# First keys by halves in a new stage order, and a sample's pooling additions on GpSimd

### Which function is being tuned?

```python
def _layer(x, cond, attend, ...):
    sa, ca, ga, sf, cf, gf = _modulation(cond, w_mod, b_mod)     # silu(cond) @ w_mod + b_mod, six vectors of 1024
    h = _rms(x, norm_mix_g) * (1 + ca) + sa
    p, q, k, v, gp, gn = split(h @ w_in)                         # p, q, k, v of 512; gp, gn of 1024
    q, k = _rms(heads(q), q_norm_g), _rms(heads(k), k_norm_g)
    na = attend(q, k, v)                                         # prompt: dense; sample: window 8 x 16 and 512 cached keys
    # pooling: 4 groups of 128 channels, windows 2, 4, 8, 16
    pooled = [window_mean(p_g, w) - p_g for w in (2, 4, 8, 16)]
    pool = concat([pooled_g @ w_pool_g]) * s_pool
    x = x + ga * ((sigmoid(gp) * (pool @ w_pool_proj) + sigmoid(gn) * (na @ w_na_proj)) @ w_o)
    h = _rms(x, norm_ffn_g) * (1 + cf) + sf
    return x + gf * _conv_ffn(h, w_up, conv_w, conv_b, w_down), k, v
```

### Which lines change?

In the head, the modulation units are loaded and used in the order 0, 2, 1, 3 (shift and scale of features 0 to 511, then of 512 to 1023), the scale vector is built by halves, and the first keys are multiplied in two halves, each when its half of the transposed rows is scaled. Taking transposes out of PSUM (`TE`) and taking transposed keys out (`KE`) are steps of their own, apart from `T` and `K3`; group 1 transposes into four banks. In the sample's attention, the additions of the sample's four pooling chains go from VectorE to GpSimd, one step of a chain behind each attention step; the pooling map of the sample (`XS`) is split from that of the prompt (`X`) and comes at output columns 3 to 6; the two gate rows (`ROW`) come at output columns 4 and 5, where they came at 2 and 3. `loads` is unchanged.

```diff
@@ _kv_plan
-    out = N(0, 1) + R(0, 1) + X(0, 1) + N(2, 3) + R(2, 3) + X(2, 3) + T(0, 0, 1, 2, 3) + [("MOD", 3)]
-    out += N(4, 5) + R(4, 5) + X(4, 5) + N(6, 7) + R(6, 7) + X(6, 7) + K(0) + K(1) + KR(0) + K(2) + KR(1) + T(1, 0) + K(3) + KR(2) + T(1, 1) + KR(3) + T(1, 2, 3) + K3(0)
-    out += K(4) + K3(1) + K(5) + KR(4) + K(6) + KR(5) + N(8) + K(7) + KR(6) + V(0) + KR(7) + N(9) + R(8, 9) + K3(2) + V(1) + X(8) + K3(3) + X(9) + V(2) + N(10) + K3(4) + V(3) + N(11)
-    out += R(10, 11) + K3(5) + X(10) + T(2, 0) + V(4) + X(11) + T(2, 1) + N(12) + K3(6) + V(5) + T(2, 2) + N(13) + R(12, 13) + K3(7) + X(12) + V(6) + T(2, 3) + V(7) + X(13)
+    out = N(0, 1) + R(0, 1) + X(0, 1) + MOD(0) + N(2, 3) + R(2, 3) + X(2, 3) + T(0, 0, 1, 2, 3) + MOD(2) + TE(0, 0, 1) + KH(0, 0) + MOD(1, 3) + TE(0, 2, 3) + KH(0, 1)
+    out += N(4) + K(0) + N(5) + R(4, 5) + X(4, 5) + K(1) + N(6, 7) + R(6, 7) + X(6, 7) + KR(0) + T(1, 0, 1, 2, 3) + K(2) + TE(1, 0, 1) + KR(1) + TE(1, 2, 3)
+    out += K(3) + KR(2) + KH(1, 0) + K3(0) + KH(1, 1) + N(8) + KR(3) + KE(0) + N(9) + K(4) + R(8, 9) + X(8) + K(5) + KR(4) + K(6) + X(9) + KR(5) + K(7) + KR(6)
+    out += K3(1) + V(0) + KE(1) + KR(7) + N(10) + K3(2) + V(1) + KE(2) + N(11) + R(10, 11) + K3(3) + X(10) + V(2) + KE(3) + K3(4) + V(3) + KE(4) + T(2, 0) + TE(2, 0) + X(11)
+    out += N(12) + K3(5) + V(4) + KE(5) + T(2, 1) + TE(2, 1) + N(13) + K3(6) + V(5) + R(12, 13) + KE(6) + T(2, 2) + TE(2, 2) + X(12) + K3(7) + V(6) + KE(7) + T(2, 3) + TE(2, 3) + X(13) + V(7)
@@ _q_plan
-    chain = [s for k in POOLS for s in _chain_plan(*k)]
+    chain = [s for k in POOLS[0:4] for s in _chain_plan(*k)]
@@ _sample_plan
-        if oc in (2, 3):
-            dense.append(("ROW", oc - 2))
+        if oc in (4, 5):
+            dense.append(("ROW", oc - 4))
+        if oc in (3, 4, 5, 6):
+            dense.append(("XS", oc - 3))
...
+    schain = [s for k in POOLS[4:8] for s in _chain_plan(*k)]
     for i, s in enumerate(steps):
         out.append(("AS", s))
         out += chain[:2]
         chain = chain[2:]
+        if not chain:
+            out += schain[:1]
+            schain = schain[1:]
@@ banks
-    banks = Turns(mod=one(0, 1, 2, 3), t0=one(4, 5, 6, 7), ...
+    banks = Turns(mod=one(0, 1, 4, 5), t0=one(4, 5, 6, 7), ...
@@ pool_engine
-        for c, u in ((0, None), (1, 0), (2, None), (3, 1), (None, 2), (None, 3)):
...
+        x_load(0)
+        x_load(1)
+        mod_unit(0, 0)
+        x_load(2)
+        x_load(3)
+        mod_unit(2, 2)
+        k_half(0)
+        mod_unit(1, 1)
+        mod_unit(3, 3)
+        k_half(1)
         for c in range(4, 8):
             x_load(c)
...
         for step, k in s_plan:
             if step == "U":
                 by_name[k[0]](*k[1:])
+            elif step == "C" and k[0] == "s":
+                kind, g, n = k
+                a, b = (T1, T2) if n % 2 else (T2, T1)
+                if n == 0:
+                    e.wait_ge(*at("pool.out", ("s", g - 1) if g else ("p", 3)))
+                    e.wait_ge(*at("PS.ev", g))
+                    e.tensor_tensor(out=b[:, 1:530], in0=pT_s[:, g, 0:529], in1=pT_s[:, g, 1:530], op=ALU.add).then_inc(*inc("pool.a", k))
+                else:
+                    d = 1 << n
+                    e.wait_ge(*at("pool.a", (kind, g, n - 1)))
+                    e.tensor_tensor(out=b[:, d:531 - d], in0=a[:, d // 2:531 - d - d // 2], in1=a[:, d + d // 2:531 - d // 2], op=ALU.add).then_inc(*inc("pool.a", k))
@@ pe_engine
-        for u in (0, 1, 2):
-            mod_feat(u, "mod")
...
-                norm_tr(c[0], c[1], "t0" if c[0] == 0 else "tr")
+                norm_tr(c[0], c[1], "t0" if c[0] < 2 else "tr")
...
-            elif step == "X":
-                e.wait_ge(*at("pool.out", ("p", k)))
-                e.wait_ge(*at("pool.out", ("s", k)))
+            elif step in ("X", "XS"):
+                e.wait_ge(*at("pool.out", ("p" if step == "X" else "s", k)))
                 e.wait_ge(*at("tables2"))
-                for t in range(4):
+                for t in ((0, 1) if step == "X" else (2, 3)):
@@ dve_engine
+            elif step == "MOD":
+                mod_add(c)
+                if c >= 2:
+                    h = c - 2
+                    f = slice(4 * h, 4 * h + 4)
+                    e.wait_ge(*at("mod.add", c))
+                    for cond in range(2):
+                        ts(G1F[:, cond, f], modF[:, cond, 8 + 4 * h:12 + 4 * h], 1.0, ALU.add).then_inc(*inc("mod.G11", (h, cond)))
+                        e.wait_ge(*at("mod.G11", (h, cond)))
+                        i = tt(G1F[:, cond, f], G1F[:, cond, f], cvec[:, f], ALU.mult)
+                    i.then_inc(*inc("mod.G1", h))
```

More of the change, by code:

```diff
@@ L71, in _kv_plan @@
     N, X, T = (lambda *cs: [("N", c) for c in cs]), (lambda *cs: [("X", c) for c in cs]), (lambda g, *i: [("T", (g, k)) for k in i])
-    K, KR, K3, V = (lambda c: [("K", c)]), (lambda c: [("KR", c)]), (lambda c: [("K3", c)]), (lambda c: [("V", c)])
+    TE, MOD, KH = (lambda g, *i: [("TE", (g, k)) for k in i]), (lambda *us: [("MOD", u) for u in us]), (lambda g, h: [("KH", (g, h))])
+    K, KR, K3, KE, V = (lambda *cs: [("K", c) for c in cs]), (lambda *cs: [("KR", c) for c in cs]), (lambda c: [("K3", c)]), (lambda c: [("KE", c)]), (lambda c: [("V", c)])
@@ L78, in _kv_plan @@
     for g in (2, 3, 4):
-        nxt = [("T", (g + 1, i)) for i in range(4)] if g < 4 else [None] * 4
+        nxt = [T(g + 1, i) + TE(g + 1, i) for i in range(4)] if g < 4 else [[]] * 4
         s = 3 * (g - 2)
         more = [N(14), N(15) + R(14, 15) + X(14), X(15) + N(16), R(16, 16) + X(16)] if g == 2 else [[]] * 4
-        out += [("KS", (g, 0))] + more[0] + [("KS", (g, 1))] + [("R1", (g, 0)), nxt[0], ("VS", s), nxt[1]] + more[1] + [
-                ("KS", (g, 2)), ("R1", (g, 1)), nxt[2], ("VS", s + 1), nxt[3]] + more[2] + [
+        out += [("KS", (g, 0))] + more[0] + [("KS", (g, 1))] + [("R1", (g, 0))] + nxt[0] + [("VS", s)] + nxt[1] + more[1] + [
+                ("KS", (g, 2)), ("R1", (g, 1))] + nxt[2] + [("VS", s + 1)] + nxt[3] + more[2] + [
@@ L84, in _kv_plan @@
                 ("KS", (g, 3)), ("R1", (g, 2)), ("VS", s + 2), ("R1", (g, 3))] + more[3]
-    return [s for s in out if s]
+    return out
 def _chain_plan(kind, g):
@@ L135, in _step_width @@
     return sum(n for _, _, _, n in TILES[t][k][2])
-COST = {"PB": 2, "PD": 2, "PA": 2, "PC": 2, "MB": 2, "MD": 2, "MA": 2, "MC": 2, "X": 3, "ROW": 8}
+COST = {"PB": 2, "PD": 2, "PA": 2, "PC": 2, "MB": 2, "MD": 2, "MA": 2, "MC": 2, "X": 2, "XS": 1, "ROW": 8}
 def _sample_plan(chain):
@@ L276, in _write_program @@
     T1, T2 = sb("T1", [128, 1088], F32, W + 58720), sb("T2", [128, 1088], F32, W + 63072)
-    raw = sb("raw", [128, 2, 257], F32, W + 57472)
+    raw = sb("raw", [128, 2, 576], F32, H0 + 16384 + 4 * 2304 + 1824)
     EB = sb("EB", [128, 2, 2 * EBW], BF16, W)
@@ L292, in _write_program @@
     one = lambda *bs: [(b,) for b in bs]
-    banks = Turns(mod=one(0, 1, 2, 3), t0=one(4, 5, 6, 7), main1=one(0, 1, 2, 3, 4), x5=one(5), tr=one(6, 7),
+    banks = Turns(mod=one(0, 1, 4, 5), t0=one(4, 5, 6, 7), main1=one(0, 1, 2, 3, 4), x5=one(5), tr=one(6, 7),
                   Q=one(2, 1, 0), R=one(6), PP=one(3), PS=[(0, 1), (2, 3)], S=[(4, 5)], O1=one(7), O2=[(6, 7)],
@@ L369, in x_load, with k_half @@
             e.dma_start(out=xat(c), in_=src).then_inc(*dma(xsem(c), c))
-        for c, u in ((0, None), (1, 0), (2, None), (3, 1), (None, 2), (None, 3)):
[L372 to L375, removed]
         ring.take("ring4", ("k",), (("KS.mm", (4, 3)),))
-        for half in range(2):
+        def k_half(half):
             e.dma_start(out=flat(R[4][:, 4 * half:4 * half + 4, :]), in_=w_in[2, :, 2048 * half:2048 * half + 2048]).then_inc(*dma("k%d" % half))
+        x_load(0)
[8 more added lines that the diff above has]
+        k_half(1)
         for c in range(4, 8):
@@ L590, in pe_engine @@
             elif step == "T":
-                norm_tr(c[0], c[1], "t0" if c[0] == 0 else "tr")
[L592 to L600, removed]
+                norm_tr(c[0], c[1], "t0" if c[0] < 2 else "tr")
+            elif step == "KH":
+                g, half = c
+                e.wait_ge(*at("hT.act", (g, 2 * half)))
+                e.wait_ge(*at("hT.dve", (g, 2 * half + 1)))
+                e.wait_ge(*at("k%d" % half))
+                for cc in range(4 * g, 4 * g + 4):
+                    key_mm(cc, half)
             elif step == "V":
@@ L884, in act_engine @@
                 rsqrt(st_x[:, a:b + 1], st_x[:, a:b + 1], eps1, "n", b)
-            elif step == "T" and hT_act(*c):
+            elif step == "TE" and hT_act(*c):
                 g, i = c
                 cond = 0 if g < 2 else 1
-                e.wait_ge(*at("mod.G1"))
+                e.wait_ge(*at("mod.G1", i // 2))
                 e.wait_ge(*at("n.tr", c))
@@ L904, in act_engine @@
                 rsqrt(st_k[:, c % 2, :], st_k[:, c % 2, :], eps1, "K", c)
-            elif step == "K3" and c % 2 == 0:
```

(25 more changed lines are left out.)

### What does the profiler show before the change?

One profiled execution on the slowest core, in us unless ns is written; L12 is line 12 of the kernel. 1 busy time (PEld: TensorE's weight loads), 2 busy tenths in 40 slices (PEclk: granted clock), 3 DMA queues, 4 the chain that ended last, 5 costly groups with the idle time before them and its releaser, 6 DMA issues.

```text
span 815.3 us, 14253 instructions; the slowest of 8 cores (809.7 to 815.3 us)
## 1 busy us (share of the span) xinstructions
PE 729.2 (89%) x4670; PEld 419.2 (51%) x4740; DVE 471.2 (58%) x712; ACT 362.4 (44%) x620; POOL 225.7 (28%) x248
## 2 busy tenths in 40 slices
PE   0356999997789999999898989999999999999997
PEld 0223455554445555565676456655555555544443
DVE  3045573468736755653535689888888888311112
ACT  3065355784464445422443664565565556100000
POOL 4124502420100010015252533443334444233320
PEclk9998899998899999999999999999999999999999
DMA  8998552397495775239629634722222222213111
GB/s 188 167 268 230 170 104 47 53 124 124 80 159 108 149 118 107 53 49 219 168 38 219 121 69 72 136 53 53 52 53 53 53 41 53 51 52 104 65 65 65
DMA packets 31146, 84.65 MB, mean 104 GB/s; under 512 B 7010, under 2 KB 16610, under 8 KB 25444
## 3 DMA queue, kind: packets, MB, share of 16 engines
q0 software_dynamic: 18432, 70.85, 46.3%
q1 hardware_dynamic: 12644, 12.89, 5.0%
HBM read 128.89 MB, written 10.49 MB: 171 GB/s over the span
## 4 chain that ended last, share of the span: by engine, by line
PE 78%; DMA 5%; issue 5%; DVE 5%; ACT 5%; POOL 2%; DVEq 0%; ACTq 0%; POOLq 0%
PE ps L841 17%; PE ps L860 14%; PE ps L845 9%; PE ps L752 6%; DMA sb_xin_b<-xp 5%; PE ps L778 4%; PE ps L765 3%; PE ps L804 3%; PE ps L641 2%; PE ps L716 2%; PE ps L619 2%; PE ps L630 2%; PE ps L731 2%; PE ps L605 2%; PE ps L695 1%
## 5 line engine op out<-in xcount | busy, mean ns | idle before, releaser
L1054 DVE SCALAR_TENSOR_TENSOR sb_tab<-ps,sb_cvec,sb_tab 128x510 f32<-128x510 f32 (+1 forms) x264 | 196.5, 749 | 30.6 <-ACT sb_tab L1038 12.2
L841 PE MATMUL ps<-sb_hT_p,sb_ring 128*128 128x512 bf16 x682 | 151.3, 379 | 1.8 <-DVE sb_tab L1054 0.6
L1038 ACT ACTIVATE sb_tab<-ps,sb_cvec 128x512 f32<-128x512 f32 x132 | 102.4, 777 | 94.5 <-PE ps L841 61.4
L506 POOL TENSOR_TENSOR sb_actT<-sb_tab 128x512 bf16<-128x512 f32 x66 | 84.0, 1272 | 147.7 <-ACT sb_tab L1019 147.7
L860 PE MATMUL ps<-sb_ring,sb_actT 128*128 128x512 bf16 x517 | 113.4, 379 | 0.6
L841 PEld LDWEIGHTS ps<-sb_hT_p,sb_ring 128*128 128x128 bf16 x704 | 68.6, 98 | 78.9 <-issue 0.8
L860 PEld LDWEIGHTS ps<-sb_ring,sb_actT 128*128 128x128 bf16 x528 | 51.7, 98 | 62.1
L845 PE MATMUL ps<-sb_hT_s,sb_ring 128*128 128x258 bf16 x704 | 81.0, 273 | 1.0 <-DVE sb_tab L1054 1.0
L845 PEld LDWEIGHTS ps<-sb_hT_s,sb_ring 128*128 128x128 bf16 x704 | 68.3, 97 | 14.7 <-issue 1.3
L1046 DVE TENSOR_TENSOR sb_ybuf<-ps,sb_GF 128x512 f32<-128x512 f32 x24 | 16.6, 692 | 93.3 <-PE ps L860 93.3
L962 ACT ACTIVATE sb_PT<-ps 128x514 bf16<-128x514 f32 (+1 forms) x72 | 44.3, 615 | 56.4 <-PE ps L716 55.8
(11 more groups left out here) (190 smaller groups left out, 1026.5 us busy)
## 6 DMA issues: line engine op xcount, KB each, us to landing
sb_ring<-w_mod POOLq DMA_DIRECT2D x12, 1024.0 KB, 12.3
sb_ring<-w_in POOLq DMA_DIRECT2D x11, 1024.0 KB, 16.3
sb_ring<-w_up POOLq DMA_DIRECT2D x11, 1024.0 KB, 9.9
sb_ring<-w_pn POOLq DMA_DIRECT2D x4, 1024.0 KB, 11.5
sb_xres_p<-xp POOLq DMA_DIRECT2D x8, 512.0 KB, 11.2
sb_ring<-w_down POOLq DMA_DIRECT2D x4, 1024.0 KB, 8.0
yp<-sb_ybuf SPq DMA_DIRECT2D x16, 256.0 KB, 2.0
sb_EB<-eb POOLq DMA_DIRECT2D x4, 708.0 KB, 12.2
```

The costliest lines, as they stand in the source:

```text
L506: e.tensor_tensor(out=dst, in0=tab[:, s, 0, :], in1=tab[:, s, 1, :], op=ALU.mult).then_inc(*inc("act.T", k))
L841: i = e.matmul(ps[:, b, :], lhsT=r[:, kc, o0:o0 + 128], rhs=hT_p[:, kc, t * 512:(t + 1) * 512], start=kc == 0, stop=kc == 7)
L1038: e.activation(out=dst, in_=src, func=AF.Identity, scale=cvc[:, ch, 1:2], bias=cvc[:, ch, 3:4]).then_inc(*inc("cv.%s0" % nm, k))
L1054: return e.scalar_tensor_tensor(out=out, in0=a, scalar=s, in1=b, op0=op0, op1=op1)
```

### How long did it take before?

| | before |
|---|---|
| time, median of 3 | 816.05 us (815.96 to 816.84) |
| profiled execution: time | 816.81 us |
| its span, slowest core (cores 809.7 to 815.3) | 815.3 us |
| TensorE busy | 729.2 us (89%) |
| VectorE, ScalarE, GpSimd busy | 471.2, 362.4, 225.7 us |
| TensorE busy, 0 to 60 us | 18.0 us |
| TensorE busy, 60 to 90 us | 21.1 of 30 us, clock 0.80 and 0.77 |
| TensorE busy, 115 to 210 us | 85.4 of 95 us |
| TensorE busy, 210 to 240 us | 23.6 of 30 us, clock 0.90 |
| TensorE busy, 240 to 400 us | 152.6 of 160 us |
| TensorE busy, from 470 us on | 336.9 us |

### What happened to the run time?

The kernel now needs 2.3% more time.

The changed kernel takes 834.67 us (median of 4, 834.1 to 835.88) beside 816.13 us (median of 4, 815.96 to 816.84): a ratio of 1.0227, 95% interval 1.021 to 1.0245, 18.5 us slower.

What follows compares the result with a forecast made beforehand. TensorE was taken to bound the kernel nearly everywhere, loads the head. 816.05 - 9 (head) - 2.5 (pooling) + 14 (12 stall, 2 lower clock) = 818.5 us, range 810.5 to 824.5.

Steps and rivals of the forecast that it cites:

- That TensorE would wait for the gate weights ahead of column 4, and by what chain: Sample's attention: weights of columns 4 and 5 load into the first gate row's buffer only after it, needed about 1.5 us later.
- The size of that wait, 12 us (9 to 16): Sample's attention, gate weights ahead of output column 4: 12 us of TensorE stall, 9 to 16.
- a median landing of 11.4 us: Gate weight load in the sample's attention: such a load was taken to land 11.4 us after issue.
- A spacing of 6.9 us between queued loads: Loads issued just ahead of the gate load: queued loads were said to land some 6.9 us apart.
- 2 us for the lower clock behind the wait: Sample's attention, after the gate weight stall: 2 us lost at a lower clock.
- 9 us from the head: Head: earlier key starts, four banks and separated key evictions were to save 9 us, 6 to 11.
- the halves of the first keys would start near 31 and 47 us: Head, first group's keys: first half starts near 31, second near 47, instead of one piece from 44.7.
- fill the gaps behind these keys: Head, 26 us from second group's keys' end to sample keys, about 18 us of work: separated evictions fill most gaps.
- 2.5 us from the pooling: Sample pooling: additions move to GpSimd, prompt's pooling stops waiting; 1.5 us on one line, 2.5 us with its neighbours.

### Why was the prediction wrong?

The main cause of the 18.5 us: the product of the first gate row was moved to just ahead of output column 4, while the gate weights of columns 4 and 5 are still loaded into the buffer that this row's weights hold. The load goes out at 285.8 us, when the row's product is done; it is needed at 287 and there at 307.8, and TensorE waits 20.8 us. Moving the rows alone, in the kernel before, made it 24.8 us slower with a wait of 18 to 21 us on the four cores compared; putting the rows one column earlier in the changed kernel took the wait away and made it 813.7 us beside 815.9.

- **That TensorE would wait for the gate weights ahead of column 4, and by what chain: right.** It was read from the plan and the list of loads, which the change left as it was, before any trace of the changed kernel.
- **The size of that wait, 12 us (9 to 16): too small, and this term carries more than half of the error (8.8 of 16.2 us).** The step that failed is the price of the load: a median landing of 11.4 us, with some 2 us of queueing added. In the run it landed 21.8 us after its issue. Two weight loads of the same size went out 4.5 and 2.3 us ahead of it and a bias load 5.3 us ahead; the three weight loads landed in the order of issue, 15.0, 19.1 and 21.8 us after their own issues. With the two weight loads put off, the gate load was there after 9 to 11 us and the wait was 7.5 to 9.5 us. So 11 to 12 us of the wait were the two loads ahead. The median did not show this, as it stands between two kinds: of its six loads, three with no other load just ahead took 7.8 to 10.1 us, one behind another 12.7, and two that went out behind several loads 18.6 and 18.8. A spacing of 6.9 us between queued loads stood in the prediction, but was not added up: four loads at 6.9 us, the first issued 5.3 us ahead of the gate load, end 22.3 us after its issue. That this comes so close to 21.8 is in part luck, since the bias load is smaller than the others (643 beside 1,024 KB).
- **2 us for the lower clock behind the wait: right.** TensorE ran 4.2 us at a granted clock of 0.50, which cost about 2.1 us.
- **9 us from the head: 3 us, of which 2 reached the attention.** That the halves of the first keys would start near 31 and 47 us (31.5 and 47.3) and the second group's keys near 59 us (59.6) was right. The step that failed is that key evictions (copies of transposed keys out of PSUM) as steps of their own fill the gaps behind these keys: one of them stood on VectorE behind the work of four later keys, the transposed keys share one PSUM bank, and TensorE stood for 5.0 us and then ran eight value products at half the clock and the next eight partly so (3.62 and 2.60 us, 1.89 at full clock). A wait of 4.5 us at the same bank, with slow value products behind it, had been in the kernel before, so the change did not remove it. With the gate rows at their old columns, moving three of these copies ahead in VectorE's and ScalarE's order let the sample's keys start 7 us earlier and took 5.6 us off the time: the forecast gain was there to be had, but not in this order.
- **2.5 us from the pooling, as the prompt's pooling would no longer wait for the sample's additions: none.** The step that failed is the reading of the wait. The 1.5 us were put down to the sample's mapped pooling, but only two of the eight cores name it, both with matmul records missing from that group; on the other six the wait is 1.3 us and named after the prompt's mapped pooling, and the kernel waits there for the prompt's alone. So TensorE had not been waiting there for the sample's additions, and 1.5 to 1.6 us stay on that line. With the rows where they cost no load, at columns 3 and 4, all waits of this stage for the prompt's mapped pooling come to 2.1 to 2.3 us, 2.9 to 3.5 before; but 3.4 us of waiting for VectorE to take a PSUM bank are new, and the stage takes 155.2 to 155.8 us, 153.5 to 155.3 before. Which part of the change makes these waits was not isolated: beside the additions, it also moves VectorE's copy buffer of the attention's output (`raw`) in memory and counts the pooling map's steps anew in the plan, which the diff as shown leaves out. The later end of the pooling has one more price: it put off the load of the tile to which the row is added, which shares the pooling's memory, and with the rows at their old columns VectorE waited up to 3.1 us for it.

With the forecast's other terms as they were, 20.8 instead of 12 makes 818.5 into 827.3; the 7.4 us from there to 834.7 are somewhat more than covered by what the head (6 to 7) and the pooling (2.5) fell short by.

### What carries over to other kernels?

When a step moves in a plan, list what its buffer feeds next: the load behind it moves too, and its slack is the time from there to its first use, not the slack of the step. Price a load by what else is on its way at that moment, as a sum of transfers from the first issue, not by a median over loads with and without others ahead of them. Before a wait is put down to what the profile names, look whether the other cores name the same, and what the kernel waits for there. Where several producers share one PSUM bank, the place of each copy out of it in its engine's order counts beside the order of the products: here three copies were worth 5.6 us.

### What did the runs show of the hardware?

Three loads of 1 MB issued on one queue within 4.5 us landed in order, 6.3 and 5.0 us apart, with the DMA engines 0.93 busy while TensorE waited; the last was there 21.8 us after its issue, where such a load with only a bias load ahead took 9 to 11 us. The Trainium skill, page "DMA: Bandwidth & Descriptors", section "Issuing engines are not separate DMA queues", says that transfers started by any engine run on the same 16 DMA engines and interleave, and that starting them from several engines saves only issue time. By it, issuing the gate load from another engine would not have spared it the transfers already under way; the share of 0.93 agrees with that, and no run here tried it.

One VectorE addition took longer while GpSimd was adding. In the kernel after, it takes 1.69 us on core 1 where the next one of its shape takes 0.69:

```profile
235.57 1.69 DVE L1066 TENSOR_TENSOR sb_mergedT_p<-sb_th 128x512 bf16<-128x512 f32 x1
...
237.97 0.69 DVE L1066 TENSOR_TENSOR sb_mergedT_p<-sb_th 128x512 bf16<-128x512 f32 x1
```

GpSimd is adding meanwhile, from 233.03 to 236.71 us:

```profile
233.03 3.68 POOL L486 TENSOR_TENSOR sb_T<-sb_T 128x527 f32<-128x527 f32 x3
```

The Trainium skill, page "SBUF — State Buffer", section "🔬 SBUF: two separate sides", says that VectorE with two SBUF inputs and a GpSimd operation take a shared port pair as an exclusive lock for a whole instruction. The 1.69 us beside 0.69 agree with it in kind. From 205 to 300 us it is one VectorE instruction on each core (1.69 us on two, 0.98 or 0.99 on six), and none in the kernel before; its cost to the whole was not measured.
